# A decoder step on eight cores: the latents cross between two stages as one fp32 copy, one gate unit moves to the end of the projections, and three joints get new step lists

**Profiler page.** The page is one execution under the profiler, slowest core; times in us unless marked ns, Lnnn a source line. Parts: engine busy times, 40 slices in busy tenths (PEclk is TensorE's granted clock), DMA queues, the critical chain, the costliest instruction groups (busy, mean ns, idle before and its releaser), DMA issues. The chain is left out here.

```text
span 696.4 us, 10717 instructions; the slowest of 8 cores (685.7 to 696.4 us)
## 1 busy us (share of the span) xinstructions
PE 645.2 (93%) x3923; PEld 564.5 (81%) x3923; DVE 416.6 (60%) x846; ACT 309.7 (44%) x620; POOL 103.2 (15%) x151
## 2 busy tenths in 40 slices
PE   3898999999999999999779989998699999998995
PEld 2787788899998999887469978798598899788973
DVE  4564555575445353333447486973588878888944
ACT  3632334244224232111235436781367675777622
POOL 0113222211212201131214223102000000001000
PEclk9899999999999999999959899998999999999999
DMA  8692434424444430131913246345900000397001
GB/s 231 198 289 75 125 97 127 123 67 141 145 137 125 103 89 24 34 115 27 277 51 115 57 145 208 116 123 139 238 6 1 1 1 1 102 323 275 3 0 63
DMA packets 44212, 78.66 MB, mean 113 GB/s; under 512 B 7760, under 2 KB 27616, under 8 KB 43520
## 3 DMA queue, kind: packets, MB, share of 16 engines
q1 hardware_dynamic: 43440, 73.25, 35.7%
q0 software_dynamic: 720, 4.72, 1.9%
HBM read 68.08 MB, written 9.87 MB: 112 GB/s over the span
## 5 line engine op out<-in xcount | busy, mean ns | idle before, releaser
L133 PE MATMUL bank<-f_w,f_xt 128*128 128x512 f32 (+1 forms) x336 | 126.0, 375 | 13.9 <-DVE f_w L701 13.9
L134 PE MATMUL bank<-f_w,f_xt 128*128 128x512 f32 (+1 forms) x336 | 124.1, 369 | 0.0
L135 PE MATMUL bank<-f_w,f_xt 128*128 128x512 f32 (+1 forms) x336 | 124.0, 369 | 0.0
L133 PEld LDWEIGHTS bank<-f_w,f_xt 128*128 128x128 f32 x336 | 66.1, 197 | 24.1 <-issue 10.4
L135 PEld LDWEIGHTS bank<-f_w,f_xt 128*128 128x128 f32 x336 | 66.3, 197 | 9.6
L134 PEld LDWEIGHTS bank<-f_w,f_xt 128*128 128x128 f32 x336 | 66.2, 197 | 8.6
L596 ACT ACTIVATE m_kw_hi<-f_kr 128x512 fp32r<-128x512 f32 (+2 forms) x20 | 11.0, 566 | 87.8 <-POOL f_kr L495 87.8
L753 DVE TENSOR_TENSOR m_kw_lo<-f_kr,m_kw_hi 128x512 fp32r<-128x512 f32 (+1 forms) x16 | 11.1, 691 | 50.9 <-ACT m_kw_hi L596 50.9
L133 PE MATMUL bank<-e_xo,e_gw_hi 128*128 128x264 f32 x128 | 38.8, 303 | 0.3 <-ACT d_zg L1192 0.3
L134 PE MATMUL bank<-e_xo,e_gw_hi 128*128 128x264 f32 x128 | 37.6, 294 | 0.0
L1908 DVE TENSOR_TENSOR t_pt<-bank,t_pt 128x512 fp32r<-128x512 f32 x48 | 32.6, 688 | 8.3 <-ACT t_pt L1862 7.4
(11 more groups left out here) (426 smaller groups left out, 1776.7 us busy)
## 6 DMA issues: line engine op xcount, KB each, us to landing
f_raw<-in_w_in SPq DMA_DIRECT2D x23, 512.0 KB, 7.0
e_gw_raw<-in_w_in SPq DMA_DIRECT2D x16, 512.0 KB, 4.6
...
```

The lines of the kernel that those rows point to most:

```text
L133: pe.matmul(out, lh, rh, start=start, stop=False)
L134: pe.matmul(out, lh, rl, start=False, stop=False)
L135: return pe.matmul(out, ll, rh, start=False, stop=stop)
```

**Starting point.**

| | us |
|---|---|
| median of 3 runs | 693.69 (692.61 to 708.88) |
| time of the profiled execution | 698.19 |
| its span, slowest core (core 7) | 696.4 |
| PE busy | 645.2 (93%) |
| DVE busy | 416.6 (60%) |
| ACT busy | 309.7 (44%) |
| POOL busy | 103.2 (15%) |

**Task.**

```python
h = rms_norm(x, norm_g);  z = h @ w_in            # 1024 -> q,k,v,gate of retention | c_q | c_kv,k_pe | gate of MLA | 2 merge gates
ret_o = head_rms(retention(q_r, k_r, v_r)) * silu(g_r)
q = (rms_norm(c_q) @ w_uq);  c_kv = rms_norm(c_kv);  k_pe = rope(k_pe)
k_nope = einsum('bsc,chn->bshn', c_kv, w_uk);  v = einsum('bsc,chv->bshv', c_kv, w_uv)
mla_o = softmax(q k^T * scale, causal) @ v * silu(g_m)     # sampled tokens: over a paged cache of 4096 latents
merged = sigmoid(mg_r) * (ret_o @ w_br_ret) + sigmoid(mg_m) * (mla_o @ w_br_mla)
y = rms_norm(x + merged @ w_out)
```

**Patch.** The latents leave `front` as one fp32 copy `ct`: the low subtraction L800 and half of the stores go. `attend` loads four blocks of it into `ct[1]`, and new steps `ct.b` split them there: ACT writes `ct[0]`, and DVE (blocks 0 to 2) or POOL (block 3, `CT_POOL`) subtracts in place. `keys.0.b` waits for these.

```diff
-    ct = [sb(f"f_ct{x}", [P, 2, P], F32R) for x in range(2)]
+    ct = sb("f_ct", [P, 2, P])
...
-                sp.wait_ge(S["ctl"], 2 * (k + 1))
+                sp.wait_ge(S["ctl"], k + 1)
                 c = column(e)
+                sp.dma_start(T["CT"][:, :, c].rearrange("c p t -> p c t"), ct[:]).then_inc(ct_st, 16)
                 for x in range(2):
-                    sp.dma_start(T["CT"][x, :, :, c].rearrange("c p t -> p c t"), ct[x][:].bitcast(F32)).then_inc(ct_st, 16)
...
-            for i in range(2):
-                load_gate(sp, T, E, i)
...
+            if n == at[CU, OTHER - 1] + 2:
+
+                sp.wait_ge(S["proj"], max(own_units[-1], at[CU, OTHER - 1]) + 1)
+                for i in range(2):
+                    load_gate(sp, T, E, i)
...
-                    v.tensor_tensor(ct[1][:], bk[:, 7, 0:KL].rearrange("p (c t) -> p c t", c=2), ct[0][:].bitcast(F32), ALU.subtract).then_inc(S["ctl"], 1)
...
-    PE_BANK = (4,) * 8 + (5, 7) * 4
+    PE_BANK = (6,) + (4,) * 7 + (5, 7) * 4
...
+                if i == 1:
+                    a.wait_ge(first.S["proj"], first.latents)
...
+                if i == 0:
+                    a.wait_ge(first.S["proj"], first.units)
...
+                if i == 0:
+                    t.wait_ge(S["ge"], 1)
...
+CT_POOL = (3,)
...
+            c = slice(b * BLK, (b + 1) * BLK)
+            sp.dma_start(ct[1][:, :, c].bitcast(F32), T["CT"][:, :, c].rearrange("c p t -> p c t")).then_inc(ct_in[b], 16)
...
+            if s[0] == "ct":
+                g.wait_ge(S["ones"], 1)
+                g.wait_ge(S["cth"], s[1] + 1)
+                c = slice(s[1] * BLK, (s[1] + 1) * BLK)
+                g.tensor_tensor(ct[1][:, :, c], ct[1][:, :, c].bitcast(F32), ct[0][:, :, c].bitcast(F32), ALU.subtract).then_inc(S["ctp"], 1)
...
+            if kind == "ct":
+                a_.wait_ge(ct_in[u], 16)
+                c = slice(u * BLK, (u + 1) * BLK)
+                copy(ct[0][:, :, c], ct[1][:, :, c].bitcast(F32), "cth")
...
+            if kind == "ct":
+                v.wait_ge(S["cth"], u + 1)
+                c = slice(u * BLK, (u + 1) * BLK)
+                low(ct[1][:, :, c], ct[1][:, :, c].bitcast(F32), ct[0][:, :, c], "ctv")
...
-                    t.wait_ge(ct_in[b], 32)
+                    for x, n in (("ctp", len([y for y in CT_POOL if y <= b])), ("ctv", len([y for y in range(b + 1) if y not in CT_POOL]))):
+                        if n:
+                            t.wait_ge(S[x], n)
...
-1:project.62 1:state.64 1:project.63 1:kt.62 1:project.64 1:project.65 1:ct.64 1:kt.65 2:ra.0 2:snew.0 2:ra.1 2:qsum.0 2:qbc.0 2:gm.0 2:ra.2 2:da.0 2:ra.3
+1:project.62 1:kt.62 1:project.63 1:project.64 1:state.64 1:project.65 1:ct.64 1:kt.65 2:gm.0 2:ra.0 2:snew.0 2:qsum.0 2:qbc.0 2:ra.1 2:ra.2 2:da.0 2:gm.1
```

More of the change, by code:

```diff
@@ L948, in turn_keys @@
                 t.wait_ge(S["ktl"], j)
-            t.wait_ge(S["ctl"], 2 * min(order(e), TILES))
+            t.wait_ge(S["ctl"], min(order(e), TILES))
             for h in range(RH):
@@ L983, in _ @@
                             turn_latent(x)
-    stage.taken, stage.S, stage.units, stage.ct_st = taken, S, NU, ct_st
+    stage.taken, stage.S, stage.units, stage.ct_st, stage.latents = taken, S, NU, ct_st, at[CU, DEC] + 1
     return stage
@@ L1776, in attend @@
     bk = E["bank"]
-    names = ("zero nil ones up_l keys kh score sa nm exp turn pth drained vals vh value out fold tot rinv dg norm aoh mergeh mergel cleared").split()
+    names = ("zero nil ones up_l keys kh score sa nm exp turn pth drained vals vh value out fold tot rinv dg norm aoh mergeh mergel cleared cth ctp ctv").split()
     S = {x: sem("t_" + x) for x in names}
@@ L2423 @@
-2:gm.6 2:turn.0 2:ql.0 2:turn.1 2:gm.7 2:score.0 2:new.0 2:gm.8 2:turn.2 2:score.1 2:turn.3 2:score.2 2:gm.9 2:turn.4 2:score.3 2:turn.5 2:score.4 2:gm.10
-2:turn.6 2:score.5 2:turn.7 2:score.6 2:score.7 2:gm.11 2:prob.0 2:gm.12 2:value.0 2:prob.1 2:prob.2 2:value.1 2:gm.13 2:value.2 2:value.3 2:prob.3 2:own.0
-2:gm.14 2:value.4 2:gm.15 2:value.5 2:last.0 2:value.6 2:value.7 2:up.0 3:keys.0.0 3:values.0.0 3:keys.0.1 3:values.0.1 3:keys.0.2 3:values.0.2 3:keys.0.3
-3:values.0.3 3:score.0.0 3:values.0.4 3:score.0.1 3:score.0.2 3:score.0.3 3:values.0.5 3:values.0.6 3:turn.0.0 3:score.1.0 3:score.1.1 3:values.0.7 3:turn.0.1
@@ new lines @@
+2:ra.3 2:head.0 2:ro.0 2:head.1 2:ro.1 2:gm.2 2:ro.2 2:head.2 2:gm.3 2:ro.3 2:do.0 2:head.3 2:gm.4 2:head.4 2:rsum.0 2:head.5 2:head.6 2:gm.5 2:rbc.0 2:head.7
+2:gm.6 2:turn.0 2:ql.0 2:gm.7 2:turn.1 2:score.0 2:gm.8 2:new.0 2:turn.2 2:score.1 2:turn.3 2:score.2 2:gm.9 2:turn.4 2:score.3 2:turn.5 2:score.4 2:turn.6
+2:gm.10 2:score.5 2:turn.7 2:score.6 2:score.7 2:gm.11 2:prob.0 2:gm.12 2:prob.1 2:value.0 2:value.1 2:prob.2 2:gm.13 2:prob.3 2:value.2 2:value.3 2:gm.14
+2:value.4 2:own.0 2:value.5 2:last.0 2:gm.15 2:value.6 2:value.7 2:up.0 3:keys.0.0 3:values.0.0 3:keys.0.1 3:values.0.1 3:keys.0.2 3:score.0.0 3:values.0.2
@@ L2463 @@
[L2463 to L2465 removed]
+1:unit.58 1:unit.59 1:unit.60 1:unit.61 2:gs.0 1:unit.62 1:unit.63 2:uq.0 1:unit.64 1:unit.65 1:unit.66 2:uq.1 2:csq.0 2:rm.0 2:qbc.0 2:gs.1 2:gs.2 2:ge.0
@@ L2484 @@
-3:values.1.3 3:score.7.2 3:turn.6.1 3:score.7.3 3:values.1.4 3:values.1.5 3:turn.6.2 3:sum.1.0 3:values.1.6 3:score.8.0 3:values.1.7 3:turn.6.3 3:score.8.1
-3:fold.5.0 3:turn.7.0 3:norm.1.0 3:turn.7.1 3:score.8.2 3:turn.7.2 3:score.8.3 3:turn.7.3 3:fold.6.0 3:keys.3.0 3:keys.3.1 3:turn.8.0 3:score.9.0 3:keys.3.2
-3:score.9.1 3:score.9.2 3:keys.3.3 3:turn.8.1 3:score.9.3 3:turn.8.2 3:turn.8.3 3:fold.7.0 3:score.10.0 3:sum.2.0 3:turn.9.0 3:score.10.1 3:score.10.2
-3:turn.9.1 3:turn.9.2 3:score.10.3 3:turn.9.3 3:score.11.0 3:split.1.0 3:fold.8.0 3:score.11.1 3:turn.10.0 3:score.11.2 3:score.11.3 3:norm.2.0 3:turn.10.1
@@ new lines @@
+2:gs.1 2:rm.1 2:gs.2 2:dm.0 2:head.0 2:rm.2 2:rm.3 2:gs.3 2:head.1 2:head.2 2:gs.4 2:gs.5 2:uq.2 2:head.3 2:uq.3 2:head.4 2:rsum.0 2:head.5 2:hr.0 2:head.6
+2:gs.6 2:rbc.0 2:head.7 2:gs.7 2:turn.0 2:ql.0 2:gs.8 2:nat.0 2:turn.1 2:new.0 2:turn.2 2:score.0 2:gs.9 2:score.1 2:gs.10 2:turn.3 2:score.2 2:turn.4 2:turn.5
+2:score.3 2:gs.11 2:score.4 2:turn.6 2:score.5 2:turn.7 2:gs.12 2:score.6 2:score.7 2:peak.0 2:prob.0 2:nat.1 2:gs.13 2:prob.1 2:nat.2 2:gs.14 2:nat.3 2:nat.4
+2:prob.2 2:nat.5 2:gs.15 2:prob.3 2:nat.6 2:own.0 2:last.0 2:nat.7 2:up.0 3:uv.0.0 3:ct.0.0 3:nil.0.0 3:ct.1.0 3:keys.0.0 3:values.0.0 3:ct.2.0 3:keys.0.1
@@ new lines @@
+3:turn.4.0 3:norm.0.0 3:turn.4.1 3:turn.4.2 3:score.5.1 3:score.5.2 3:score.5.3 3:turn.4.3 3:fold.3.0 3:keys.2.0 3:keys.2.1 3:turn.5.0 3:keys.2.2 3:keys.2.3
+3:score.6.0 3:score.6.1 3:turn.5.1 3:turn.5.2 3:score.6.2 3:turn.5.3 3:score.6.3 3:fold.4.0 3:sum.1.0 3:values.1.0 3:values.1.1 3:turn.6.0 3:values.1.2
+3:values.1.3 3:score.7.0 3:turn.6.1 3:score.7.1 3:values.1.4 3:score.7.2 3:score.7.3 3:values.1.5 3:turn.6.2 3:split.0.0 3:values.1.6 3:values.1.7 3:score.8.0
+3:turn.6.3 3:score.8.1 3:fold.5.0 3:turn.7.0 3:norm.1.0 3:turn.7.1 3:score.8.2 3:turn.7.2 3:score.8.3 3:turn.7.3 3:fold.6.0 3:keys.3.0 3:keys.3.1 3:turn.8.0
```

128 lines of the change are left out of this document (60 added, 68 removed).

**Predicted.** TensorE was taken as the bound, busy 645.2 of 696.4 us, with losses at the ends of stages 1 and 2. Gains of 6.4 + 4.3 = 10.7 us took 693.7 to 683.0 us; 8 in 10 range 677.5 to 690.7.

**Outcome.** Change in run time: -1.4%.

| | us |
|---|---|
| median after, 4 runs | 685.05 (682.40 to 755.12) |
| median before, 4 runs | 694.39 (692.61 to 708.88) |
| ratio after to before | 0.986, 95% interval 0.982 to 0.991 |
| profiled execution after, its span (core 1) | 684.61, 682.7 |

The change saves 1.4%, 9.6 us, where 10.7 were forecast. The interval leaves out 1, but the gain is less than the 2% that the prediction took for what a measurement can tell. The two longest times, 755.12 and 708.88, are of disturbed runs and not in the ratio. Timed once more in a later session (the run r_after), the same kernel gave 0.991 (0.990 to 0.993), some 6 us. The two intervals barely touch, so sessions differ by more than the interval of one of them tells.

What follows compares the result with a forecast made beforehand.

Steps and rivals of the forecast that it cites:

- second joint: End of stage 2 into attention: halved latent loads land sooner, the same work is done 4.3 us earlier (2.5 to 5.0).
- First joint: End of stage 1 into stage 2: gate 0 fills a hole and `snew` starts earlier; gain 6.4 us (3.3 to 8.4).
- (a) to (c): From `kt` to `snew`: one low part awaited, gate 0 in the 2.65 us hole, low part of the keys 2.1 us earlier.
- (c): Between `kt` and `snew`: work leaves DVE and ACT, so the low part of the keys comes 2.1 us earlier.
- (d): `snew` to `qbc`: the norm chain's 2.08 us stay; `qbc` ends at 353.4 at full clock, 356.5 at half.
- (e): Behind `qbc`: TensorE stands about 2 us in a new hole; gate 1 starts at 357.5 to 360.6.
- two signs of error: TensorE waits over 2 us for block 2 or 3, or stage 2 lengthens by what the first joint won.
- The rest: Fewer subtractions and stores in stage 1 bring nothing; the third joint's list brings 0, with 1.2 us either way.
- (1): Rival: the clock stays full through the first joint, giving 681.0 us; chance 0.20.
- (2): Rival: stage 2 gives back the first joint's gain, TensorE waiting for gate weights; 689.4 us; chance 0.13.
- (3): Rival: at the second joint the halved loads don't land sooner, and block 3's split adds 3.4 us; 690.7 us; chance 0.08.
- (4): Rival: closing gaps lowers the granted clock to about 0.943 over some 180 us; 694.5 us; chance 0.05.

Runs made afterwards that it cites:

- gate_back: The changed kernel with only gate unit 0 put back behind the broadcast of the query norms; 0.995 (0.991 to 1.000) of the kernel before.
- rm_back: The changed kernel with ScalarE's copy of `rm.0`, and with it GpSimd's subtraction, put back behind gate 2's rounding; 0.986 (0.984 to 0.988) of the kernel before.
- r_before: The kernel before the change, without an edit, profiled once more; mean span over the eight cores 688.3 us.

**Why the prediction came out.**

The sum was near, 10.7 us against 9.6 (some 6 in the later session), but by the stretches two of its terms were wrong and cancelled in part: the second joint gave about 3 us less than forecast, and 2.3 us came from a first stage for which nothing was forecast, most of them the clock of four cores in one execution. So the number came near in part by luck.

**First joint, (a) to (c): right.** `kt` waits for one low part (1.02 us for 1.36), gate 0's matmuls stand in the old hole, `ra.0` follows without a wait, and from `kt` to `snew` it is 4.7 us in place of 7.1, 2.4 less where 2.1 was forecast. gate_back has this 4.7 without the gate, as (c) reckoned, and shows that the place of the gate is worth 3.9 us.

**(d): wrong in one step.** "The 2.08 us of the chain DVE, POOL, DVE stay": they became 3.48. The prediction priced GpSimd's overlap for block 3, at the other joint, and missed it here, though the lists show `rm.0` moved up; rm_back shows 1.05 of the 1.40 us to be that. The Trainium skill, SBUF — State Buffer, Who interferes with whom, says that a VectorE instruction with two SBUF inputs contends with a GpSimd instruction that reads SBUF; 1.47 us against 0.42 agrees with it. `qbc` so ended 13.3 us behind `kt`, at the half-clock end of the forecast (10.3 to 13.4).

**(e): right in kind, smaller.** The hole ahead of gate 1 was 0.9 us and not 2, since `qbc` was late and slow; gate 1 started 17.3 us behind `kt`, where 14.4 to 17.5 was forecast. The clock fell in the hole ahead of `qbc` and stayed low into gate 1, as assumed. Up to `head.0` that made 5.3 us for the 6.4 forecast, within its bounds; that the whole stretch shows 6.6 is 1.3 us from the rest of stage 2, for which nothing was forecast.

**Second joint: the step that failed.** "The same work is done 4.3 us earlier" took the waits of the earlier trace rows for those of the kernel. They are core 7's, the longest of eight (7.2 us, mean 5.0). r_before has a mean of 5.0 too. And "under 1 us" for the first score was 2.9 us on core 1 and 1.1 on the mean, though 0.4 in r_after: on core 1 the rotary keys came 21.5 us behind the first issue of the loads (461.61 to 483.10), where 19.5 were reckoned. On core 7 itself the joint got 2.5 us shorter (25.2 to 22.7), the lower bound; on the mean of both pairs 1.2. Neither of the two signs of error named came: TensorE waited over 2 us on core 1, but for the score and not for block 2 or 3.

**The rest.** 0.7 us longer on the mean, within the 1.2 allowed. 0.4 of it is the third joint's wait, 1.6 us on every core with the change (the last of the four lines of waits above) for 1.2 before; the cause of the others stays open.

**Rivals.** The clock stayed full through the first joint on no core (1). Stage 2 kept the first joint's gain (2). The halved loads did land sooner (3): block 3 was there 6.2 to 10.9 us behind the up-projections' end on the sixteen cores of both executions, where it took 12.0 to 17.2 before. ScalarE came to it only after 12.5 us or more (478.85 on core 1), held up by its own list; ScalarE did wait for block 1's load on twelve of those sixteen cores, and TensorE for the rotary keys' on nine. The mean granted clock went from 0.948 to 0.963 (0.959 to 0.972 in r_before) up to 0.973 to 0.979, and not down (4). This rival's ground was the 0.94 of the earlier trace rows, which is core 7's: cores 0 to 3 of the same execution were granted 1.00 in the same stretch, without a gap. Core 7 came to `kt` at 343.2 and cores 0 to 3 at 336.7, so more than the 4.5 us by which that execution was over the median lay there, and not at the joints.
